# Seven half-size products for the gate columns Z, as a seventh unit of each attention pair

## The edit

The Z columns leave the state stage. Each attention pair loads a fifth tile (Z) and projects it as a seventh unit, by seven half-size products, turned like V, into the buffer `qraw`; ACT stores the 256 KB to DRAM (`gate_rows`). In the state stage ACT reads a group's Z back, and computes its sigmoid behind the issue of the row loads (`cs_rows`) and of the store of the group before. The slots go round over 40 tiles instead of 32, the tile that each first load of the state stage waits for changes with them, and the counts of the semaphores follow. Some semaphores are merged.

```diff
-    PHASES = [("na", 8, 12, [2, 4, 8, 12]), ("ssd", 8, 8, [4, 6, 8, 8]), ("out", 4, 4, [2, 2, 4, 4]),
+    PHASES = [("na", 8, 14, [2, 4, 8, 12]), ("ssd", 8, 6, [4, 6, 4, 4]), ("out", 4, 4, [2, 2, 4, 4]),
...
                 if phase == "ssd":
-                    return sp.wait_ge(acc_full, na_filled((30, 31, 29)[s]))
+                    return sp.wait_ge(acc_full, na_filled((39, 37, 38)[s]))
...
-        for n in (0, 2, 1, *range(3, 32)):
+        for n in (0, 2, 1, *range(3, 40)):
...
-            at = (COL_Q, COL_GATE, COL_K, COL_V)[n % 4] + (n // 4) * TILE
+            at = (COL_Q, COL_GATE, COL_K, COL_V, COL_Z)[n % 5] + (n // 5) * TILE
...
         def ssd(i):
...
-            slot_free("ssd", i, 2)
-            load(2, w_in[:, :, ds(at[1], TILE)])
...
             na_unit(i, 5, lambda: na_sums(i, 2, ksq[:, 1, :]))
+            na_unit(i, 6)
...
-            loaded(2, "ssd", g)
-            for tb in range(2):
-                dst = accumulate("ssd", 6 + tb, g)
-                tokened(dst[:, 0:TILE], 2, tb).then_inc(acc_full, 1)
             if not first:
                 ssd_features(s)
...
+        def gate_store(a):
+            act.wait_ge(n_made, 7 * a + 7)
+            act.dma_start(z_scratch[:, 2 * a * T:(2 * a + 2) * T], qraw.rearrange("p a b -> p (a b)")).then_inc(z_saved, 16)
...
-            for tb in range(2):
-                full("ssd", 6 + tb, g)
-                A(zraw[:, tb, :], bank[tb][:, 0:TILE], ACT.Copy)
-                A(zexp[:, tb, :], bank[tb][:, 0:TILE], ACT.Exp, scale=-1.0).then_inc(acc_free, 1)
-            act.wait_ge(acc_free, BANKS["ssd"] + 8 * g + 8)
+            at = g * (2 * T) if isinstance(g, int) else act.snap(g * (2 * T))
+            act.dma_start(zraw.rearrange("p a b -> p (a b)"), z_scratch[:, ds(at, 2 * T)]).then_inc(z_back, 16)
+            cs_rows(g)
+            if not first:
+                feature_store(g - 1)
+            act.wait_ge(z_back, 16 * g + 16)
             e = zexp.rearrange("p a b -> p (a b)")
+            A(e, zraw.rearrange("p a b -> p (a b)"), ACT.Exp, scale=-1.0).then_inc(s_zx, 1)
+            act.wait_ge(s_zx, g + 1)
             A(e, e, ACT.Ln, bias=1.0).then_inc(s_zl, 1)
...
-            cs_rows(g)
-            if not first:
-                feature_store(g - 1)
...
+            na_combine(i, 5, vtok[:, 2:4, :])
+            if i < 7:
+                sums_one(n + 5)
             late_part(i, 5)
-            na_combine(i, 5, vtok[:, 2:4, :])
+            if i < 7:
+                sums_two(n + 5)
+            na_combine(i, 6, qraw)
```

More of the change, by code:

```diff
@@ L119, in build, with program @@
     f_scratch = nc.dram_tensor("ssd_columns", (P, DC * T), F32, kind="Internal").ap()
+    z_scratch = nc.dram_tensor("gate_rows", (P, DC * T), F32, kind="Internal").ap()
     with ExitStack() as ctx:
-        program(nc, ctx, ins, out, scratch, x_scratch, y_scratch, f_scratch)
-def program(nc, ctx, ins, out, scratch, x_scratch, y_scratch, f_scratch):
+        program(nc, ctx, ins, out, scratch, x_scratch, y_scratch, f_scratch, z_scratch)
+def program(nc, ctx, ins, out, scratch, x_scratch, y_scratch, f_scratch, z_scratch):
     def sb(name, *shape):
@@ L375, in na_filled @@
     def na_filled(n, whole=True):
-        return 12 * (n // 4) + (2, 4, 8, 12)[n % 4] - (0 if whole else 1)
+        return 14 * (n // 5) + (2, 4, 8, 12, 14)[n % 5] - (0 if whole else 1)
     Y_SUM = {j: halves(yT, DC, n % 2, n // 2) for n, j in enumerate((1, 2, 3, 4))}
@@ L410, in loads @@
             extra = 16 * (i + 1) if phase == "ssd" else (16 * 8 if g > GROUPS["ssd"] else 0)
-        if s == 3 and g > GROUPS["ssd"]:
+        if s > 1 and g > GROUPS["ssd"]:
             extra = -16 * 8
-        extra += 16 * ((3, 3, 2, -8)[s] + EARLY[s])
+        extra += 16 * ((6, 5, 5, -8)[s] + EARLY[s])
         return 16 * (g + 1) + 16 * i + extra
@@ L422, in program @@
     late_in = [sem(f"late_in{r}") for r in range(2)]
-    early_taken, late_taken, late_sum, x_moved, y_saved, y_back, wdt_in = (sem(n) for n in ("early_taken", "late_taken", "late_sum", "x_moved", "y_saved", "y_back", "wdt_in"))
+    early_taken, late_taken, late_sum, x_moved, y_saved, y_back, wdt_in, z_saved, z_back = (sem(n) for n in ("early_taken", "late_taken", "late_sum", "x_moved", "y_saved", "y_back", "wdt_in", "z_saved", "z_back"))
     consts_in, params_zeroed, c_in, params_in, x_in, ctx_in, ssd_in = (
@@ L436, in program @@
     na_sqd, na_t, n_made = sem("na_sqd"), sem("na_t"), sem("n_made")
[L437 to L440, removed]
+    (na_ss, na_rs, na_lnfree, na_kq, na_hk_in, na_sc, na_max, na_p, na_pn, na_pt, na_pts, na_po, na_y) = names("na", "ss", "rs", "lnfree", "kq", "hk_in", "sc", "max", "p", "pn", "pt", "pts", "po", "y")
+    (d_full, d_abs, d_log, d_a, d_cs, d_csout, d_rows, d_rowsb, d_store, csb_in) = names(
+        "dt", "full", "abs", "log", "a", "cs", "csout", "rows", "rowsb", "store", "csb_in")
     (s_conv, s_exp, s_silu, s_pads, s_xt, s_xtk, s_xe, s_cb, s_st, s_h, s_dd, s_ed, s_wm, s_yi, s_ys, s_t1, s_yz,
@@ L449, in program @@
     t_made, s_made, c_made, x_new = (sem(n) for n in ("t_made", "s_made", "c_made", "x_new"))
-    (na_ge, s_ce, s_cl, s_zl, s_ze, sc_e, sb_gx, sb_gl, sb_ge, ch_gx, ch_gl, ch_ge) = (
-        sem(f"sig_{n}") for n in ("na", "ssd_c", "ssd_cl", "ssd_zl", "ssd_z", "sc", "sb_x", "sb_l", "sb", "ch_x", "ch_l", "ch"))
+    (na_ge, s_ce, s_cl, s_zx, s_zl, s_ze, sc_e, g2_x, g2_l, sb_ge, ch_ge) = (
+        sem(f"sig_{n}") for n in ("na", "ssd_c", "ssd_cl", "ssd_zx", "ssd_zl", "ssd_z", "sc", "g2_x", "g2_l", "sb", "ch"))
     (sb_kq, sb_z, sb_abs, sb_log, sb_stay, sb_w, sb_p, sb_po, sb_y, sb_g) = names(
@@ L578, in _ @@
                 sp.dma_start(x_scratch, xT[:, :, :].rearrange("p a b -> p (a b)")).then_inc(x_moved, 16)
-            if n % 4 == 1 and n > 4:
-                na_biases(n // 4 - 1)
+            if n % 5 == 1 and n > 5:
+                na_biases(n // 5 - 1)
         na_biases(7)
         def ssd(i):
-            at = [columns(i, COL_X), columns(i, COL_Z)]
+            at = columns(i, COL_X)
             half = [COL_B + i * P, COL_C + i * P] if isinstance(i, int) else [
@@ L587, in ssd @@
             slot_free("ssd", i, 0)
-            load(0, w_in[:, :, ds(at[0], TILE)])
+            load(0, w_in[:, :, ds(at, TILE)])
             slot_free("ssd", i, 1)
@@ L813, in na_values @@
             pe.wait_ge(na_pts, 2 * a + h + 1)
-            pe.wait_ge(n_made, 6 * a + 6)
+            pe.wait_ge(n_made, 7 * a + 6)
             wait(pe, na_y, 2 * a + h)
@@ L840, in na_unit @@
         def na_unit(i, u, midway=None):
-            j = (0, 1, 2, 2, 3, 3)[u]
-            n, k = 4 * i + j, 12 * i + 2 * u
-            s, turned = na_slot(n), j == 3
+            j = (0, 1, 2, 2, 3, 3, 4)[u]
+            n, k = 5 * i + j, 14 * i + 2 * u
+            s, turned = na_slot(n), j > 2
             x, sums = (HC, C_SUM) if u in (3, 5) else (H, X_SUM)
@@ L1558, in na_staging @@
         def na_staging(i, u, part):
-            k = 12 * i + 2 * u + part
+            k = 14 * i + 2 * u + part
             flat = staged0.rearrange("p a b -> p (a b)")
@@ L1564, in na_staging @@
             if part == 0:
-                wait(act, n_made, 6 * i + u)
+                wait(act, n_made, 7 * i + u)
             width = 2 * P if i + u == 0 else (4 - part) * P
@@ L1569, in na_square @@
         def na_square(i, n, dst, src, unit):
-            act.wait_ge(n_made, 6 * i + unit + 1)
+            act.wait_ge(n_made, 7 * i + unit + 1)
             wait(act, na_ss, 3 * i + (1 if n > 0 else 0))
@@ L1574, in na_sigmoid @@
         def na_sigmoid(i):
-            act.wait_ge(n_made, 6 * i + 2)
+            act.wait_ge(n_made, 7 * i + 2)
             wait(act, na_y, 2 * i)
@@ L1588, in na @@
             a = i - 1
+            if not first:
+                gate_store(a)
             na_staging(i, 0, 0)
@@ L1614, in na @@
             na_staging(i, 5, 1)
+            na_staging(i, 6, 0)
+            na_staging(i, 6, 1)
         for i in range(8):
             na(i)
+        gate_store(7)
         act.dma_start(wdt, w_in[:, :, COL_DT:COL_DT + NDT]).then_inc(wdt_in, 16)
@@ L1670, in conv_in @@
             if n == 2:
-                act.wait_ge(acc_free, BANKS["ssd"] + 8 * g + 4)
+                act.wait_ge(acc_free, BANKS["ssd"] + 6 * g + 4)
             seqs = 2 if n < 3 else 1
@@ L1748, in ssd @@
             A(e, e, ACT.Exp, scale=-1.0).then_inc(s_ze, 1)
-            cs_rows(g)
-            if not first:
-                feature_store(g - 1)
         ssd_setup()
+        act.wait_ge(z_saved, 16 * 8)
         iterations(act, 8, ssd)
@@ L1871, in combined, with sigmoid2 @@
             act.wait_ge(c_made, TILES[phase] + 4 * i + s + 1)
-        def sigmoid2(phase, i, inner, log, whole):
+        def sigmoid2(phase, i, before, whole):
             e = g2exp.rearrange("p a b -> p (a b)")
             combined(phase, i, 2)
[L1876 to L1879, removed]
```

(31 more changed lines are left out.)

## The program it belongs to

```python
def na_ssd_mixer(h, hc, w_in, ...):
    p = h @ w_in                      # columns Q, GATE_A, Z, K, V (2048 each), X, B, C, dt
    pc = hc @ w_in[:, base:]          # K, V, X, B, dt for the context
    ya = neighbourhood_attention(q, k, v, kc, vc, rpb).reshape(b, seq, NA_WIDTH)   # 16 heads
    ya = ya * jax.nn.silu(cols(p, COL_GATE_A, NA_WIDTH, 0))
    y_ssd, yc_ssd = bidirectional_ssd(lat, con, a, update_ctx)                    # 8 groups
    yb = gated_group_rmsnorm(y_ssd + d * lat[0], cols(p, COL_Z, SSD_WIDTH, 0), ssm_norm_g)
    out = jnp.concatenate([ya, yb], axis=-1) @ w_out

def gated_group_rmsnorm(y, z, g):
    yz = (y.reshape(b, seq, SSD_WIDTH) * jax.nn.silu(z.astype(jnp.float32))).reshape(b, seq, SSD_GROUPS, -1)
    yz = yz * lax.rsqrt(jnp.mean(yz * yz, axis=-1, keepdims=True) + EPS)
    return (yz.reshape(b, seq, SSD_WIDTH) * g.astype(jnp.float32)).astype(z.dtype)
```

## Baseline

| | before |
|---|---|
| time, median of 3 runs (lowest to highest) | 2653.05 us (2652.7 to 2653.71) |
| profiled execution: its time, its span | 2649.54 us, 2647.9 us |
| granted PE clock over the span | 0.998 |
| busy share of the span: PE, PE weight load, DVE, ACT | 98%, 87%, 64%, 18% |
| 260 to 390 us (attention): PE, DVE busy of 130 us | 130.00, 98.66 us |
| 1040 to 1170 us (state): PE, DVE busy of 130 us | 130.00, 84.03 us |
| the same stretches: share of the DMA engines | 0.67, 0.33 |

### One profiled run, no edit

The page is one execution under the profiler, slowest core; times in us unless marked ns, Lnnn a source line. Parts: engine busy times, 40 slices in busy tenths (PEclk is TensorE's granted clock), DMA queues, the critical chain, the costliest instruction groups (busy, mean ns, idle before and its releaser), DMA issues. The chain is left out here.

```text
span 2647.9 us, 41365 instructions
## 1 busy us (share of the span) xinstructions
PE 2595.9 (98%) x17317; PEld 2309.4 (87%) x17317; DVE 1698.5 (64%) x2792; ACT 476.8 (18%) x922; POOL 60.9 (2%) x85
## 2 busy tenths in 40 slices
PE   5899999999999999999999999999999999999999
PEld 2399999999996877777778998888889999999999
DVE  6878777777775666666655536555566655556643
ACT  2121111112121222222220002111111112122211
POOL 1000000000000000000000000000000000000000
PEclk9999999999999999999999999999999999999999
DMA  9956666557555233333354546555654555555542
GB/s 379 364 172 219 197 217 197 188 193 231 186 171 156 83 113 115 115 115 115 115 206 159 169 150 191 180 154 175 189 162 159 150 166 150 153 156 158 166 147 76
DMA packets 382239, 453.90 MB, mean 171 GB/s; under 512 B 20885, under 2 KB 352265, under 8 KB 381065
## 3 DMA queue, kind: packets, MB, share of 16 engines
q1 hardware_dynamic: 350176, 352.03, 43.2%
q0 software_dynamic: 21776, 83.89, 8.7%
q10 hardware_dynamic: 10136, 15.79, 1.7%
HBM read 443.49 MB, written 8.19 MB: 171 GB/s over the span
## 5 line engine op out<-in xcount | busy, mean ns | idle before, releaser
L668 PE MATMUL bank<-hT,w 128*128 128x128 f32 (+2 forms) x4192 | 653.7, 314 | 4.2 <-ACT hT L1463 2.7
L668 PEld LDWEIGHTS bank<-hT,w 128*128 128x128 f32 x4192 | 548.4, 192 | 101.5 <-issue 87.4
L668 PE MATMUL bank<-yT,w 128*128 128x128 f32 (+1 forms) x3776 | 526.4, 299 | 1.5 <-DVE yT L2448 1.0
L668 PEld LDWEIGHTS bank<-yT,w 128*128 128x128 f32 x3776 | 493.2, 192 | 23.5 <-DVE yT L2448 1.2
L668 PE MATMUL bank<-w,hT 128*128 128x256 f32 (+2 forms) x2816 | 485.2, 332 | 2.2 <-ACT hT L1463 2.2
L668 PEld LDWEIGHTS bank<-w,hT 128*128 128x128 f32 x2816 | 439.4, 191 | 48.3 <-issue 8.3
L1463 ACT ACTIVATE work<-bank 128x512 f32<-128x512 f32 (+3 forms) x294 | 150.9, 522 | 1197.1 <-PE bank L668 1093.2
L1463 ACT ACTIVATE work<-work 128x512 f32<-128x512 f32 (+4 forms) x287 | 165.9, 584 | 278.1 <-DVE work L2298 156.1
L2137 DVE SCALAR_TENSOR_TENSOR work<-xT,silc,work 128x512 f32<-128x512 f32 x240 | 180.3, 751 | 34.9 <-DMA xT<-in_ada_w 28.1
L668 PE MATMUL bank<-work,hT 128*128 128x256 f32 x768 | 168.6, 379 | 0.0
L668 PEld LDWEIGHTS bank<-work,hT 128*128 128x128 f32 x768 | 145.4, 190 | 19.5
(11 more groups left out here) (252 smaller groups left out, 2535.6 us busy)
## 6 DMA issues: line engine op xcount, KB each, us to landing
w<-in_na_ssd_w_in SPq DMA_DIRECT2D x47, 2048.0 KB, 11.3
xT<-in_ada_w POOLq DMA_DIRECT2D x64, 1024.0 KB, 8.7
w<-in_sc_w_in SPq DMA_DIRECT2D x32, 2048.0 KB, 14.2
w<-in_w_in SPq DMA_DIRECT2D x32, 2048.0 KB, 10.6
w<-in_na_ssd_w_out SPq DMA_DIRECT2D x16, 2048.0 KB, 10.0
w<-in_na_ssd_w_in SPq DMA_DIRECT2D x18, 1024.0 KB, 8.8
w<-in_sc_w_out SPq DMA_DIRECT2D x8, 2048.0 KB, 8.8
w<-in_w_out SPq DMA_DIRECT2D x8, 2048.0 KB, 9.0
```

The lines of the kernel that those rows point to most:

```text
L668: return nc.tensor.matmul(dst, lhsT, rhs, start=start, stop=stop, skip_group_check=free)
```

## A guess before measuring

The prediction took PE to bound both stages. Longer attention stage less time back from Z plus the X tile's stall, 102 - 80 + 11 = 33 us slower, gave 2686 us, between 2664 and 2702 us, with chance 0.86 of slower.

## Measured

Slower: a run takes 1.6% more time than it did.

The changed kernel takes 2695.5 us (median; 2693.97 to 2696.89) where the kernel before took 2652.88 in the same comparison: a ratio of 1.0162, 95% interval 1.015 to 1.0174, or 42.6 us more. The profiled execution after took 2696.4 us with a span of 2694.7 us. That is 46.8 us above the span before, of which 3.7 us arise before anything changed: the second unit of the first pair begins at 137.48 instead of 133.82 us, behind a first unit that ran at a lower granted clock (0.91 and 0.92 in the two stretches from 100 to 140 us, 1.00 in the kernel before).

What follows compares the result with a forecast made beforehand.

Steps and rivals of the forecast that it cites:

- The unit: Attention stage: each of eight added half-size Z projections takes 12.8 us of PE, lengthening the stage by 102 us.
- The X tile: Start of the state stage: first X load waits for slot 0, held by the last Z tile; one 11.3 us stall.
- What comes back from Z: State stage: without Z products a group takes 58 us instead of 68, giving back 80 us over eight groups.
- two waits: State group: PE waits about 2.7 us for the SiLU of B, then about 1 us for X's weight sums.
- The strongest way to the other side: State stage: DVE keeps PE full, and a unit runs nearer 12 us: about 2647 us; chance of faster 0.06.
- The 20 us: State stage: DVE idles about 20 of a group's 68 us while PE is busy throughout.

## Afterwards

### Why the prediction was right, and where a term was off

**The main cause.** The kernel became 42.6 us slower because the Z products had been cover in the state stage and became a full price in the attention stage. Eight half-size units lengthened the attention stage by 100.2 us, with no wait in it. The direct products that they replace were 110.6 us of PE by their rows, but only 68.9 us of time: that is what the changed kernel loses again when dead products of the same shape are put where Z's had been (2764.36 against 2695.5 us). The rest is at the border of the stages: 9.3 us of waiting for the first X tile, whose slot the last Z tile now holds to the end of the attention stage, and 1.8 us of slower products behind it. 100.2 - 68.9 + 11.1 = 42.4 us. The two profiles by themselves give 67.4 us in place of 68.9: from the first X product, less the 1.8 us, to the last 160 records of the output projection, the time falls from 605.0 to 537.6 us.

**The unit, forecast at 12.8 us each and 102 in all: held.** The trace after has 100.2 us, or 12.5 us a unit. Busy times of a group of rows overlap a little at their seams, so the 114 ns a record that the forecast went by are slightly more than the pace: 64 records that are 7.31 us by their row are followed by the next ones after 7.14 us.

**The X tile, forecast at 11.3 us of load time: held, the size in part by luck.** The wait was there, but of 9.3 us: the load was issued at 909.13 us, when the last Z product had ended, and its products began at 918.40. The 1.8 us of slow products behind it, which the forecast did not have, bring the sum to 11.1. With X loaded into a slot that falls free earlier, and nothing else changed, the kernel took 2685.95 us, 9.6 us less, without the wait and without the slow products.

**What comes back from Z, forecast at 80 us: the term that was off.** The forecast said a group of 58 us instead of 68, with PE waiting 2.7 us for the SiLU of B and about 1 us for the sums of X's weights. The trace has 58.74 us; 2.69 us; and 0.90 and 1.34 us in two groups, none in the others. The error was to count ten microseconds for all eight groups. By the period, from one copy of the turned X to the next, it is 9.3 us, or 74 us for eight; and the ends of the stage are worse than its middle. From the first X product up to the first copy it is 7.4. Behind the first group PE waits 1.17 and 2.49 us, the 16 records that follow take 6.67 instead of 3.62 us, and the period is 60.8 us. Behind the last group PE waits 5.6 us, where it waited 1.6, for the copy of the turned B ahead of the output projection, and the first 32 records there take 9.03 instead of 7.07 us. So 68.9 us came back instead of 80, and these 11 us, less the 2 that the units were counted too dear, are the difference between the 2686 us forecast and the 2695.5 measured.

**How the waits hang together: not as the forecast put it.** It added two waits as separate terms. They are two places on one circle, in which each step waits for the one before: B's products, the normalisation behind them, then DVE's list (convolutions and SiLUs of B and C, the copy of the turned X, the sums of X's weights), then the next X products. The normalisation is that of the group before and needs nothing of B: it comes behind B because ACT's program takes B out of PSUM first, at 1107.11 us after 8.45 us of waiting for PE, and the squares next. The other order of these two steps was not run. With the turning of B moved behind the next group's first X products, the wait for the SiLU of B vanished and the one for the sums grew to 4.3 us; the kernel took 2708.26 us, 12.8 more. With the sums moved into DVE's idle time ahead of the normalisation the wait for them vanished, but for the first group, and the one for the SiLU stayed; 2689.43 us, 6.1 less. With both moved the groups fell to 55.4 us and the kernel to 2676.2, 19.3 less.

**The strongest way to the other side** was that DVE would run ahead far enough to keep PE full, and that a unit would take nearer 12 us. A unit takes 12.5. DVE does not get ahead: its wait for the normalisation, which hangs on B's products, is 6.07 us after and 6.08 before. (The 20 us that the forecast has DVE idle in a group are the waits of its timeline; by its busy share, 84.03 of 130 us, it is 24.)

Even with all three edits (X in the slot that falls free earlier, B turned later, the sums made earlier) the kernel takes 2662.05 us, 0.36% (0.22 to 0.51) more than before. The 10 us that the half-size products save in PE work are eaten by what is left of the circle (groups of 55.4 us for 54.2 us of products) and by the two ends of the state stage.

### What to carry to other kernels

Before moving work off a busy engine, ask what that engine would wait for in the gap: work that waits for nobody can be worth less where it stands than its rows say (here 68.9 of 110.6 us) and cost its full time where it goes (here 100.2 us). Dead work of the same shape, put back, measures that worth directly. When a wait is removed and the time does not follow, look for a second place on the same circle of dependences, and remove both before judging either. And when the number of tiles in a ring changes, work out again which slot the next stage finds free first.

### What the runs showed of the hardware

Short waits cost more than their length, through TensorE's clock, and where they stand decides whether that matters. The windows view after (us, the busy time and records of PE, weight load, DVE, ACT and POOL, then the granted clock, the DMA share and GB/s):

```profile
1170.00:1300.00 130.00, 120.60 (x521) 92.47 (x520) 96.98 (x207) 33.97 (x65) 0.00 (x0) 0.97 0.37 107
1300.00:1430.00 130.00, 119.05 (x502) 91.19 (x502) 94.77 (x212) 34.24 (x63) 0.00 (x0) 0.95 0.46 160
```

In the kernel before the granted clock is 1.00 in both stretches. The drop lies right behind the waits: after 2.69 us of idling, eight transposes took 1.97 us instead of 1.04, and the granted clock from 1117.03 to 1119.21 us is 0.50, 1.2 instead of 2.4 GHz. With one of the same waits in another group they took 1.09 at a granted clock of 1.00 (1410.87 to 1412.00 us), so it does not follow every wait. The Trainium skill (TensorE: Matmul & The Clock Gate, Part 1) names these two as the states of the clock and says that activity releases the upper one; the rows agree: from 1122 to 1126 us, with PE busy again, the granted clock is 1.00.

In the changed kernel the slow stretch behind that wait costs next to nothing: the X products that follow have to wait for DVE anyway. Where the clock stayed up behind the wait for the SiLU, PE then waited 0.90 or 1.34 us for the sums; where it fell, the records took up that time and there was no second wait. Behind the first group the period stays within 58.73 to 58.82 us either way. In the kernel with only the turning of B moved, a wait stood directly ahead of the X products, with no later wait to take up the loss: 4.25 us of waiting added 2.8 us of slow products, and the group grew from 58.74 to 61.42 us.
